# Layer 1's expert stage joins the conformer's program: no meeting of the engines between them, and the normed tiles are turned at other points of TensorE's order

## The chip, the cores and the metric

The kernel runs on one core of a Trainium2 chip. The time is the device time of one execution in microseconds; the figure for a kernel is the median of its runs. A profile of one execution stands beside it, with its own time.

## What is computed

Two layers over 256 latent tokens of width 1024. Layer 0 mixes tokens with a bidirectional state-space scan, layer 1 with a conformer convolution module. Behind each mixer stands the same mixture of experts. All of it is float32. What matters here is the joint of layer 1, in the reference's words:

```python
u = jax.nn.silu(layer_norm(u, ln_g, ln_b))
yl = u @ w_out + b_out
x = x + g1 * rms_norm(yl, norm_mix_post[i])
hl = rms_norm(x, norm_ffn_pre[i]) * (1 + sc2) + sh2
scores = jax.nn.sigmoid(hl @ router_w)
```

Then eight of 64 experts are chosen for each token (four of eight groups first), `y = (silu(h @ gate) * (h @ up)) @ down` is taken for each chosen pair, weighed and summed, a shared expert is added, and `x = x + g2 * rms_norm(f)` ends the layer.

## The kernel before

Tokens are cut into two tiles of 128 (`TT = 2`, index `t`), the width into eight chunks of 128 (`KD = 8`). The program is written by hand for each engine: a stage is a `Block` with one function for each of SyncE, TensorE, ScalarE and VectorE; each engine runs its own list in order, and semaphores tie the lists together. There is no planner: the order of the calls is the order of the work. At the end of a stage `release` (L129) clears the semaphores and makes all engines meet (L132); the next stage then starts on every engine.

**Layer 1's first stage**, `conformer` (L1771), ends with the output projection. `project_out(k, t)` (L1881) multiplies chunk `k` of tile `t` by `w_out`; a product of float32 with 512 columns shows as two records for each half of the width, so one call is four records of L1885. Chunks 0 to 3 of both tiles come first, then 4 to 7 of tile 0, then 4 to 7 of tile 1. The last chunk of a tile signals `out_done`.

**The helper `front`** (L922) is what stands between a mixer and its experts, in both layers. For each tile ScalarE (`square`, L958) and VectorE (`update`, L975) go back and forth: sum of squares of the projection (L962), its root, the gain and the addition to `x` (L988, L989), sum of squares of the new `x` (L966), its root, and the normed tile (L994), which signals `xn_ready`. TensorE's `turn(pe, t)` (L943) transposes that tile by eight products with the identity into PSUM (L946) and signals `ht_ps` after four and after eight. Then ScalarE writes four chunks of the turned tile with gain and offset (`turned_left`, L1006) and VectorE the other four (`turned_right`, L1010). For tile 0 this is done inside `square` and `update`; for tile 1 the expert stage does it as its first work. ScalarE handles tile 0 whole, its four turned chunks included, before it begins with tile 1. `first_tile` (L950) is TensorE's shared expert product of tile 0, `shared_in(..., 0, 32)` (32 products, 64 records of L1017), and its router product `logits` (16 records of L1024).

TensorE's list at the joint is

```python
            for t in range(TT):
                for k in range(4, KD):
                    project_out(k, t)
                    if t == 1 and k == KD - 2:
                        fr.turn(pe, 0)
            fr.first_tile(pe)
            fr.turn(pe, 1)
```

and then come the release and the meeting.

**The expert stage**, `moe` (L1109), starts with the turned chunks of tile 1, four steps of `logits` of tile 1, each waiting for one chunk of ScalarE and one of VectorE, a reduction of the router product (L1197), the sigmoid (L1361), a chain of small VectorE operations that choose the experts (L1415 to L1444), counts by TensorE (L1210 to L1216), and the last 36 records of tile 1's shared product. VectorE then ranks the experts by load and writes their numbers (L1476, `ids_ready`). SyncE, which has loaded fixed experts until then, reads the numbers and streams the other experts' weights (`load_gate_up_half`, L1037, and `load_down`, L1051), 3 MB for each expert, into six slots for gate and up and eight for down. A slot is filled again when the products that read it are done. At its start this stage loads the down weights of four experts (L1051 for `n` in 0 to 3) into the buffer that held `w_out`. The loop over 26 tiles of experts (two, three or four experts in one tile) gathers tokens (L1258), turns them (L1266), multiplies by gate and up (L1310), by down (L1343) and scatters (L1277).

Of the kernel before, what the change touches and what calls it, by code (L numbers as in the profile page):

```python
# [15 lines left out]
P = 128  # L16
D = 1024
KD = D // P
T = 256
# [116 lines left out]
def build(nc, a):  # L136

    with ExitStack() as ctx:
# [20 lines left out]
        with ExitStack() as s:  # L159
            m = moe_buffers(c, s, 0)  # L160
            ssd(nc, c, a, b, m)
            c.release()
            moe(nc, c, a, m, 0)
            c.release()
        with ExitStack() as s:
            f = conformer_buffers(c, s)
        with ExitStack() as s:
            m = moe_buffers(c, s, 1)
            conformer(nc, c, a, f, m)
            c.release()  # L170
            moe(nc, c, a, m, 1)
# [61 lines left out]
def ssd(nc, c, a, b, m):  # L233
# [48 lines left out]
    with nc.Block() as block:  # L282
# [81 lines left out]
        def _(pe):  # L364
# [215 lines left out]
            fr.first_tile(pe)  # L580
            fr.turn(pe, 1)
# [340 lines left out]
def front(c, a, m, layer):  # L922
# [78 lines left out]
    f.out_done, f.load, f.load_more, f.turn, f.first_tile, f.square, f.update = out_done, load, load_more, turn, first_tile, square, update  # L1001
# [107 lines left out]
def moe(nc, c, a, m, layer):  # L1109
# [37 lines left out]

    with nc.Block() as block:
        @block.sync
        def _(sp):  # L1150
            for n in range(4):
                load_down(sp, a, m, layer, n, n, m.dn_landed[n])
            for part in range(2):
                sp.wait_ge(sgu_ps, part + 1)
                load_gate_up_half(sp, a, m, layer, 5, 5, part, m.gu_landed[5])
            load_down(sp, a, m, layer, 5, 5, m.dn_landed[5])
            sp.wait_ge(ids_ready, 1)
            for g, tile in enumerate(plan):
                if g < FIXED // 2:
                    continue  # L1160
                n = tile.n
                own = range(before[g], before[g] + n)
                e = [sp.value_load(m.tab[0:1, col:col + 1], min_val=0, max_val=E - 1) for col in tile.cols]  # L1163
                for pair in range(0, n, 2):
                    for part in range(2):
                        for i in range(pair, pair + 2):
                            sp.wait_ge(gu_ps, 2 * home[own[i] - GU_SLOTS] + part + 1)
                            load_gate_up_half(sp, a, m, layer, own[i], e[i], part, m.gu_landed[own[i] % GU_SLOTS])
                if g == FIXED // 2:
                    sp.wait_ge(tab_ready, 1)  # L1170
                    load_down(sp, a, m, layer, 4, 4, m.dn_landed[4])
                if g == FIXED // 2 + 1:
                    sp.wait_ge(shared_done, 1)
                    load_down(sp, a, m, layer, DN_SLOTS - 1, behind_shared, m.dn_landed[DN_SLOTS - 1])
                for i, at in enumerate(own):
                    if at == DN_SLOTS - 1:
                        behind_shared = e[i]
                        continue
                    if at >= DN_SLOTS:
                        sp.wait_ge(y_ps, 2 * home[at - DN_SLOTS] + 2)  # L1180
                    load_down(sp, a, m, layer, at, e[i], m.dn_landed[at % DN_SLOTS])
            sp.dma_start(m.bc[:, 0, :], bc_row(a, (3, 9)[layer])).then_inc(m.bc_landed, 16)
            pairs = overflow_pairs(sp, m)
            spill.load(sp, pairs)
            end.move(sp)

        @block.tensor
        def _(pe):
            for k in range(4):
                pe.wait_ge(h2_act, k + 1)  # L1190
                pe.wait_ge(h2_dve, k + 1)
                mm = logits(pe, c, m, 1, (k,))
            mm.then_inc(lg_half, 1)
            shared_in(pe, c, m, 1, 0, 2)
            pe.wait_ge(lg_sb, 1)
            for t in range(TT):
                mm = pe.matmul(pa[:, 1, E * t:E * (t + 1)], half[:, P * t:P * (t + 1)], c.cst[:, C_TWO:C_TWO + E], start=True, stop=True)  # L1197
            mm.then_inc(lg_ps, 1)
            shared_in(pe, c, m, 1, 2, 4)

            pe.wait_ge(scores, 1)
            for t in range(TT):
                for k in range(KD):
                    mm = pe.transpose(pa[:, 2 * t + k // 4, P * (k % 4):P * (k % 4 + 1)], c.hT[:, k, P * t:P * (t + 1)], ident)
                mm.then_inc(h_back, 1)
            shared_in(pe, c, m, 1, 4, 14)

            pe.wait_ge(chosen, 1)
            cb = m.rb[:, 0]
            pe.matmul(pt[:, 3, 0:E], m.tub[:], cb[:, 0, :], start=True, stop=True)  # L1210
            pe.matmul(pt[:, 3, E:2 * E], m.tub[:], cb[:, 1, :], start=True, stop=False)
            pe.matmul(pt[:, 3, E:2 * E], m.oneb[:], cb[:, 0, :], start=False, stop=True)
            for t in range(TT):
                mm = pe.matmul(pt[0:E, 3, 2 * E:2 * E + 1], cb[:, t, :], m.oneb[:, 0:1], start=t == 0, stop=t == TT - 1)
            for t in range(TT):
                mm = pe.matmul(pt[0:E, 3, 3 * E:4 * E], m.oneb[:, 0:E], cb[:, t, :], start=t == 0, stop=t == TT - 1)  # L1216
            mm.then_inc(cum_ps, 1)
            shared_in(pe, c, m, 1, 14, 16).then_inc(sgu_ps, 1)
            shared_in(pe, c, m, 1, 16, 32).then_inc(sgu_ps, 1)

            def turn_parts():

                pe.wait_ge(parts, 1)
                turned = pa[0:E, 1, :].bitcast(BF16)
                for n in range(4):
                    for t in range(TT):
                        pe.transpose(turned[:, P * (2 * n + t):P * (2 * n + t + 1)], m.rb[:, 1 + n, t, :], m.idb[:])
                pe.matmul(pa[0:E, 3, 402:403], m.tub[0:E, 0:E], m.nbb[:], start=True, stop=True).then_inc(tr_ps, 1)

            def tables():  # L1230

                pe.wait_ge(tr_sb, 1)
                pe.wait_ge(oh_ready, 1)
                for t in range(TT):
                    pe.matmul(pa[:, 2, NB * t:NB * (t + 1)], m.trb[:, t, :], m.oh[:], start=True, stop=False, skip_group_check=True)
                    pe.matmul(pa[:, 2, NB * t + E:NB * (t + 1)], m.negb[:], m.jm[:], start=False, stop=True, skip_group_check=True)
                for n in range(3):
                    for t in range(TT):
                        at = NB * n + (TT * NB if t == 0 else 0)
                        pe.matmul(pa[:, 2 + t, at:at + NB], m.trb[:, 2 + 2 * n + t, :], m.oh[:], start=True, stop=True)  # L1240
                pe.matmul(pa[0:1, 3, 3 * NB:4 * NB], m.pixb[0:E, :], m.oh[:], start=True, stop=True)
                pe.matmul(pa[0:1, 3, 4 * NB:4 * NB + 1], m.nbb[:], m.oneb[0:E, 0:1], start=True, stop=True).then_inc(tab_ps, 1)

            def shared_out():

                for t in range(TT):
                    for h in range(2):
                        for j in range(2):
                            mm = pe.matmul(pa[:, 2 * t + h, :], sact[:, t, P * j:P * (j + 1)], sdw[:, j, 512 * h:512 * (h + 1)], start=False, stop=False, skip_group_check=True)  # L1249
                mm.then_inc(shared_done, 1)  # L1250

            def gather(g):

                pe.wait_ge(s_ready, g + 1)
                for h in range(2):
                    for part in range(2):
                        for t in range(TT):
                            mm = pe.matmul(pt[:, 1 + h, :], m.sr[:, t, :], m.hr[:, part, t, 512 * h:512 * (h + 1)],  # L1258
                                           start=part + t == 0, stop=part + t == 2)
                    mm.then_inc(x_ps, 1)  # L1260

            def turn(g):

                pe.wait_ge(x_sb, 2 * g + 2)
                for k in range(KD):
                    mm = pe.transpose(pt[:, 1 + k // 4, P * (k % 4):P * (k % 4 + 1)], X[:, P * k:P * (k + 1)], ident)  # L1266
                    if k % 4 == 3:
                        mm.then_inc(xt_ps, 1)

            def scatter(g, banks):  # L1270

                pe.wait_ge(y_lo, 2 * g + 2)
                if g == 0:
                    pe.wait_ge(wb_ready, 1)
                for t, h in banks:
# [852 lines left out]
```

## Time and profile before

| what | us |
|---|---|
| median of three runs | 1610.68 |
| lowest and highest of the three | 1609.15, 1612.43 |
| the profiled execution's own time | 1608.33 |
| its span, first to last instruction | 1606.5 |
| TensorE busy (matmul) | 1475.3 (92% of the span) |
| VectorE busy | 660.7 (41%) |
| ScalarE busy | 411.3 (26%) |
| weights read from memory | 526.45 MB, 329 GB/s over the span |

A profile's times count from the first instruction. PE is TensorE's products, PEld its weight loads, DVE VectorE, ACT ScalarE, SPq SyncE's queue of transfers. A row of a timeline is: start, duration, engine, line, operation, what it writes from what, shape, count, and in brackets how long the engine stood idle before it and what ended that. In a table by stretches the column PEclk is the granted clock of TensorE: 1.00 is 2.4 GHz, 0.50 is 1.2 GHz.

### The profile page before, as it was taken

How to read it: one execution, taken by the hardware profiler on the slowest of the kernel's cores; microseconds unless marked ns; L12 is line 12 of the kernel's file. 1: busy time of each engine (PE TensorE's matmuls, PEld its weight loads, DVE VectorE, ACT ScalarE, POOL GpSimd, SP SyncE). 2: the span in 40 equal slices, each digit the busy share in tenths (PEclk: the TensorE clock that was granted, in tenths of full speed). 3: DMA queues.
4: the chain of work that ended last, by engine and by line, in shares of the span. 5: the costliest groups of instructions: out<-in, count | busy, mean ns of one | idle time of the engine just before them, and what ended most of it. 6: DMA issues, size and time to landing. Idle time of an engine off the chain costs nothing. (4 is left out here: it accounts for less than half of the span.)

```text
span 1606.5 us, 21313 instructions
## 1 busy us (share of the span) xinstructions
PE 1475.3 (92%) x8060; PEld 776.6 (48%) x8060; DVE 660.7 (41%) x1344; ACT 411.3 (26%) x725; POOL 3.7 (0%) x6
## 2 busy tenths in 40 slices
PE   4999999999998999999989848998999999998974
PEld 2655656566564444444434317746444444443431
DVE  2677877778344222222222216835422222222221
ACT  3333333334132222222212111033211222121211
POOL 0000000000000000000000000000000000000000
PEclk9999999999999999999999978999999999999997
DMA  9766577536546999999999966484699999999994
GB/s 375 286 265 244 212 265 274 220 124 240 230 189 250 407 421 421 421 422 421 421 421 420 420 281 275 112 325 169 271 406 422 421 420 422 421 421 420 420 420 203
DMA packets 76642, 530.01 MB, mean 330 GB/s; under 512 B 8869, under 2 KB 12389, under 8 KB 17530
## 3 DMA queue, kind: packets, MB, share of 16 engines
q1 hardware_dynamic: 76538, 528.62, 81.3%
q8 instruction: 66, 1.08, 0.3%
q14 instruction: 38, 0.31, 0.1%
HBM read 526.45 MB, written 2.14 MB: 329 GB/s over the span
## 5 line engine op out<-in xcount | busy, mean ns | idle before, releaser
L1310 PE MATMUL pt<-gu,bc 128*32 128x512 f32 (+1 forms) x1600 | 263.2, 609 | 41.6 <-DMA gu<-in_gate_up 21.2
L395 PE MATMUL pa<-hT,gu 128*128 128x512 f32 (+1 forms) x512 | 196.6, 539 | 1.9 <-ACT hT L624 1.9
L1310 PEld LDWEIGHTS pt<-gu,bc 128*32 128x32 f32 (+1 forms) x1600 | 80.2, 122 | 215.3 <-issue 212.9
L1523 DVE TENSOR_REDUCE wsl<-pt 64x1 f32<-64x3 f32 (+2 forms) x128 | 20.3, 158 | 391.4 <-PE pt L1288 388.9
L1310 PE MATMUL pt<-guy,bc 128*64 128x512 f32 (+1 forms) x384 | 147.8, 611 | 4.2 <-DMA gux<-in_gate_up 4.2
L1310 PE MATMUL pt<-gux,bc 128*64 128x512 f32 (+1 forms) x320 | 147.9, 616 | 0.0
L395 PEld LDWEIGHTS pa<-hT,gu 128*128 128x128 f32 x512 | 96.5, 190 | 90.1 <-issue 86.3
L1537 DVE TENSOR_TENSOR ys<-pt,ys 128x512 fp32r<-128x512 f32 x104 | 71.9, 692 | 164.4 <-ACT ys L1394 164.4
L1277 PE MATMUL pa<-ys,st 128*128 128x512 f32 x416 | 122.9, 418 | 5.7 <-DVE ys L1537 5.7
L1385 ACT ACTIVATE sg<-pt 128x256 f32<-128x256 f32 x52 | 20.0, 384 | 386.1 <-PE pt L1310 386.1
L1258 PE MATMUL pt<-hr,sr 128*128 128x512 f32 x416 | 109.7, 406 | 6.4 <-DVE sr L1095 3.3
L1343 PE MATMUL pt<-dn,actT 128*64 128x512 f32 (+1 forms) x576 | 109.4, 597 | 1.7 <-DMA dn<-in_down 1.7
L1394 ACT CAST ys<-pt 128x512 fp32r<-128x512 f32 x104 | 60.9, 585 | 163.4 <-PE pt L1343 163.4
L1369 ACT COPY bc<-pt 128x512 f32<-128x512 f32 x104 | 61.0, 586 | 155.4 <-PE pt L1258 155.4
L1343 PE MATMUL pt<-hT,actT 128*32 128x512 f32 (+1 forms) x288 | 100.1, 639 | 0.0
L1277 PEld LDWEIGHTS pa<-ys,st 128*128 128x128 f32 x416 | 70.7, 188 | 58.2 <-issue 38.8
L226 DVE SCALAR_TENSOR_TENSOR conv_out<-bc,vec,conv_out 128x512 f32<-128x512 f32 (+1 forms) x128 | 87.7, 685 | 4.5
L1258 PEld LDWEIGHTS pt<-hr,sr 128*128 128x128 f32 x416 | 74.5, 189 | 20.8 <-DVE sr L1095 3.6
L1310 PEld LDWEIGHTS pt<-guy,bc 128*64 128x64 f32 (+1 forms) x384 | 41.6, 129 | 80.1 <-issue 80.1
L1492 DVE COPY bc<-pt 128x512 f32<-128x512 f32 x50 | 34.6, 692 | 94.3 <-PE pt L1266 94.3
L1343 PE MATMUL pt<-dnz,actT 128*32 128x512 f32 (+1 forms) x160 | 63.7, 634 | 10.4 <-DMA dny<-in_down 10.4
L1343 PE MATMUL pt<-dny,actT 128*32 128x512 f32 (+1 forms) x128 | 63.6, 644 | 0.0
(350 smaller groups left out, 1780.1 us busy)
## 6 DMA issues: line engine op xcount, KB each, us to landing
gu<-in_gate_up SPq DMA_DIRECT2D x176, 1024.0 KB, 25.9
dn<-in_down SPq DMA_DIRECT2D x64, 1024.0 KB, 26.9
guy<-in_gate_up SPq DMA_DIRECT2D x40, 1024.0 KB, 26.1
gux<-in_gate_up SPq DMA_DIRECT2D x40, 1024.0 KB, 26.7
hT<-in_down SPq DMA_DIRECT2D x32, 1024.0 KB, 26.9
dn<-in_ada_rest SPq DMA_DIRECT2D x28, 1024.0 KB, 16.7
gu<-in_w_in SPq DMA_DIRECT2D x7, 3072.0 KB, 11.0
dnz<-in_down SPq DMA_DIRECT2D x16, 1024.0 KB, 26.3
```

Of the source, the lines that this page charges most:

```text
L226: ins = dve.scalar_tensor_tensor(out=out, in0=at(tap), scalar=w(tap), in1=out, op0=ALU.mult, op1=ALU.add)
L395: mm = pe.matmul(out[:, 0:2 * T - t0], w[:, k, :], c.hT[:, k, t0:2 * T], start=k == 0, stop=k == KD - 1)
L1258: mm = pe.matmul(pt[:, 1 + h, :], m.sr[:, t, :], m.hr[:, part, t, 512 * h:512 * (h + 1)], start=part + t == 0, stop=part + t == 2)
L1277: mm = pe.matmul(pa[:, 2 * t + h, :], m.st[:, g % 2, P * t:P * (t + 1)], m.ys[:, part, 512 * h:512 * (h + 1)], start=g + part == 0, stop=F ...
L1310: mm = pe.matmul(pt[rows, 0, :], XT[:, k, rows], m.gu[own[i] % GU_SLOTS][:, 512 * k:512 * (k + 1)], start=k == 0, stop=k == KD - 1)
L1343: mm = pe.matmul(pt[rows, 3 - h, :], scaled[:, j, rows], m.dn[own[i] % DN_SLOTS][:, cols], start=j == 0, stop=j == 1)
L1369: signal(act, act.copy(X[:, 512 * h:512 * (h + 1)], pt[:, 1 + h, :]), x_sb, 2 * g + h + 1)
L1385: signal(act, act.activation(m.sg[:, 0:F], pt[:, 0, 0:F], ACT.Silu), silu_done, g + 1)
L1394: act.copy(m.ys[:, 0, 512 * h:512 * (h + 1)], pt[:, 3 - h, :]).then_inc(y_hi, 1)
L1492: signal(dve, dve.tensor_copy(XT[:, 4:8, :].rearrange("p k s -> p (k s)"), pt[:, 2, :]), xt_dve, g + 1)
L1523: dve.tensor_reduce(m.wsl[rows, :], pieces[rows, i, :], AX.X, ALU.add).then_inc(wsl_ready, 1)
L1537: dve.tensor_tensor(m.ys[:, 1, cols], pt[:, 3 - h, :], m.ys[:, 0, cols].bitcast(F32), ALU.subtract).then_inc(y_lo, 1)
```

## The change

Three things. `moe` no longer opens a block of its own but returns its four engine functions; `experts_alone` wraps them in a block for layer 0, and `conformer` calls them at the ends of its own engine functions, so that layer 1 has no release and no meeting there. Where the meeting was, waits stand: SyncE for both tiles' `out_done`, ScalarE for the third and VectorE for the fourth `ht_ps`. In the conformer the first tile is turned behind the last projection chunk and not ahead of it. The second tile is turned inside the first tile's shared product, after 30 of its 32 products and ahead of its router product. Layer 0 keeps its order (`ahead` is 32).

```diff
@@ build @@
-            moe(nc, c, a, m, 0)
+            experts_alone(nc, moe(c, a, m, 0))
             c.release()
...
             conformer(nc, c, a, f, m)
-            c.release()
-            moe(nc, c, a, m, 1)
@@ front @@
-    def first_tile(pe):
+    def first_tile(pe, ahead):
         pe.wait_ge(ht_act, 4)
         pe.wait_ge(ht_dve, 4)
         pe.wait_ge(m.sgw_landed, 32)
-        shared_in(pe, c, m, 0, 0, 32)
+        shared_in(pe, c, m, 0, 0, ahead)
+        if ahead < 32:
+            turn(pe, 1)
+            shared_in(pe, c, m, 0, ahead, 32)
         pe.wait_ge(m.w_landed, 16)
         logits(pe, c, m, 0)
+        if ahead == 32:
+            turn(pe, 1)
@@ ssd @@
-            fr.first_tile(pe)
-            fr.turn(pe, 1)
+            fr.first_tile(pe, 32)
@@ moe @@
-def moe(nc, c, a, m, layer):
+def moe(c, a, m, layer, fr=None):
...
+    def sync(sp):
+        if fr:
+            sp.wait_ge(fr.out_done, TT)
+        for n in range(4):
+            load_down(sp, a, m, layer, n, n, m.dn_landed[n])
...
+    def scalar(act):
         ch = Chain(act, r_act)
+        if fr:
+            act.wait_ge(fr.ht_ps, 3)
         for k in range(4):
             signal(act, turned_left(act, c, m, 1, k), h2_act, k + 1)
...
+    def vector(dve):
         ch = Chain(dve, r_dve)
+        if fr:
+            dve.wait_ge(fr.ht_ps, 4)
         for k in range(4):
             signal(dve, turned_right(dve, c, m, 1, k + 4), h2_dve, k + 1)
@@ conformer @@
+    experts = moe(c, a, m, 1, fr)
...
             fr.load_more(sp)
+            experts.sync(sp)
...
                 for k in range(4, KD):
                     project_out(k, t)
-                    if t == 1 and k == KD - 2:
-                        fr.turn(pe, 0)
-            fr.first_tile(pe)
-            fr.turn(pe, 1)
+            fr.turn(pe, 0)
+            fr.first_tile(pe, 30)
+            experts.tensor(pe)
...
             fr.square(act)
+            experts.scalar(act)
...
             fr.update(dve)
+            experts.vector(dve)
```

## Rows read from the trace of the kernel before

**Rows 1.** The chain that ended last, in order of time: start, us, what.
```profile
1106.97 0.47 ACT hT L1006
...
1354.12 1.83 SPq L1037
```

**Rows 2.** Stretches: length, busy time (count) by engine, PEclk, DMA share, GB/s.
```profile
1130.20:1134.00 3.80, 3.80 (x25) 1.59 (x21) 1.16 (x8) 0.00 (x0) 0.00 (x0) 1.00 0.03 11
1194.00:1565.00 371.00, 350.25 (x2096) 159.47 (x2096) 94.09 (x220) 81.09 (x154) 0.00 (x0) 0.99 1.01 421
```

**Rows 3.** Timeline at the joint, first tile: projection, norm, turn, turned chunks.
```profile
1073.64 15.61 PE L1885 MATMUL pa<-dn,cvs 128*128 128x512 f32 x36
...
1084.20 1.02 ACT L962 ACTIVATE bc<-pa 128x1024 f32<-128x1024 f32 x1 [15.28 <-PE pa L1885]
...
1090.84 0.75 DVE L994 TENSOR_SCALAR hT<-x,mnrm 128x1024 f32<-128x1024 f32 x1
...
1091.65 1.09 PE L946 MATMUL pt<-cst,hT 128*128 128x128 f32 x8 [2.40 <-DVE hT L994]
1092.41 1.93 ACT L1006 ACTIVATE hT<-pt,adac 128x128 f32<-128x128 f32 x4 [1.86 <-PE pt L946]
...
1092.58 3.38 PE L1885 MATMUL pa<-dn,cvs 128*128 128x512 f32 x4
1092.86 1.75 DVE L1010 TENSOR_SCALAR hT<-pt,adac 128x128 f32<-128x128 f32 x4 [1.26 <-PE pt L946]
```

**Rows 4.** The same timeline further on: shared product, second tile, meeting, expert stage.
```profile
1095.75 7.55 PE L1017 MATMUL pt<-hT,gux 128*128 128x128 f32 x64
...
1096.05 1.02 ACT L962 ACTIVATE bc<-pa 128x1024 f32<-128x1024 f32 x1 [1.72 <-PE pa L1885]
...
1102.39 1.28 ACT L973 ACT_TABLE_LOAD   x1
...
1102.67 0.75 DVE L994 TENSOR_SCALAR hT<-x,mnrm 128x1024 f32<-128x1024 f32 x1
...
1103.23 1.09 PE L1024 MATMUL pa<-hT,dnz 128*64 128x128 f32 x16
...
1104.25 1.09 PE L946 MATMUL pt<-cst,hT 128*128 128x128 f32 x8
1106.94 1.95 SPq L1051 DMA_DIRECT2D dn<-in_down  x4
1106.97 1.93 ACT L1006 ACTIVATE hT<-pt,adac 128x128 f32<-128x128 f32 x4 [3.08 <-PEq L132]
1107.39 1.75 DVE L1010 TENSOR_SCALAR hT<-pt,adac 128x128 f32<-128x128 f32 x4 [3.97 <-PEq L132]
```

**Rows 5.** Stretches of the joint, as in Rows 2.
```profile
1086.00:1089.00 3.00, 3.00 (x8) 1.14 (x6) 2.67 (x3) 0.16 (x1) 0.00 (x0) 1.00 0.92 367
1092.82:1096.24 3.42, 3.42 (x7) 1.50 (x6) 1.64 (x4) 1.60 (x5) 0.00 (x0) 0.50 0.00 0
...
1109.90:1113.30 3.40, 3.40 (x18) 3.40 (x18) 1.35 (x17) 2.03 (x4) 0.00 (x0) 0.50 1.02 431
1116.88:1117.97 1.09, 0.00 (x1) 0.00 (x1) 0.93 (x5) 0.00 (x0) 0.00 (x0) 1.00 1.05 443
1122.70:1124.26 1.56, 0.00 (x0) 0.00 (x0) 0.71 (x2) 0.60 (x1) 0.00 (x0) 1.00 0.79 252
1137.82:1139.47 1.65, 0.01 (x1) 0.00 (x0) 1.55 (x6) 0.00 (x0) 0.00 (x0) 1.00 1.08 432
1140.62:1144.02 3.40, 3.10 (x12) 2.20 (x11) 0.58 (x2) 1.54 (x3) 0.00 (x0) 0.50 1.00 412
```

**Rows 6.** Timeline of the expert stage's first steps.
```profile
1110.48 0.95 PE L1197 MATMUL pa<-cst 128*128 128x64 f32 x4
...
1118.41 4.29 PE L1017 MATMUL pt<-hT,gux 128*128 128x128 f32 x36
...
1132.99 4.96 SPq L1037 DMA_DIRECT2D gu<-in_gate_up  x4
```

More of the change, by code:

```diff
@@ L1000, in front @@
     f = Bag()
-    f.out_done, f.load, f.load_more, f.turn, f.first_tile, f.square, f.update = out_done, load, load_more, turn, first_tile, square, update
+    f.out_done, f.ht_ps, f.load, f.load_more, f.turn, f.first_tile, f.square, f.update = out_done, ht_ps, load, load_more, turn, first_tile, square, update
     return f
@@ L1146, in moe @@
     end = ffn_end(c, a, m, layer, moe_done)
+    def sync(sp):
[3 more added lines that the diff above has]
+            load_down(sp, a, m, layer, n, n, m.dn_landed[n])
+        for part in range(2):
+            sp.wait_ge(sgu_ps, part + 1)
+            load_gate_up_half(sp, a, m, layer, 5, 5, part, m.gu_landed[5])
+        load_down(sp, a, m, layer, 5, 5, m.dn_landed[5])
+        sp.wait_ge(ids_ready, 1)
+        for g, tile in enumerate(plan):
+            if g < FIXED // 2:
+                continue
+            n = tile.n
+            own = range(before[g], before[g] + n)
+            e = [sp.value_load(m.tab[0:1, col:col + 1], min_val=0, max_val=E - 1) for col in tile.cols]
+            for pair in range(0, n, 2):
+                for part in range(2):
+                    for i in range(pair, pair + 2):
+                        sp.wait_ge(gu_ps, 2 * home[own[i] - GU_SLOTS] + part + 1)
+                        load_gate_up_half(sp, a, m, layer, own[i], e[i], part, m.gu_landed[own[i] % GU_SLOTS])
+            if g == FIXED // 2:
+                sp.wait_ge(tab_ready, 1)
+                load_down(sp, a, m, layer, 4, 4, m.dn_landed[4])
+            if g == FIXED // 2 + 1:
+                sp.wait_ge(shared_done, 1)
+                load_down(sp, a, m, layer, DN_SLOTS - 1, behind_shared, m.dn_landed[DN_SLOTS - 1])
+            for i, at in enumerate(own):
+                if at == DN_SLOTS - 1:
+                    behind_shared = e[i]
+                    continue
+                if at >= DN_SLOTS:
+                    sp.wait_ge(y_ps, 2 * home[at - DN_SLOTS] + 2)
+                load_down(sp, a, m, layer, at, e[i], m.dn_landed[at % DN_SLOTS])
+        sp.dma_start(m.bc[:, 0, :], bc_row(a, (3, 9)[layer])).then_inc(m.bc_landed, 16)
+        pairs = overflow_pairs(sp, m)
+        spill.load(sp, pairs)
+        end.move(sp)
@@ L1148, in moe, with experts_alone @@
+    stage = Bag()
+    stage.sync, stage.tensor, stage.scalar, stage.vector = sync, tensor, scalar, vector
+    return stage
+def experts_alone(nc, experts):
     with nc.Block() as block:
@@ L1150, in _ @@
         def _(sp):
[L1151 to L1181, printed above, removed]
@@ L1195, in _ @@
[L1195 to L1205, printed above, removed]
@@ L1206, in _ @@
[L1206 to L1275, printed above, removed]
-                    for part in range(2):
-                        mm = pe.matmul(pa[:, 2 * t + h, :], m.st[:, g % 2, P * t:P * (t + 1)], m.ys[:, part, 512 * h:512 * (h + 1)],
-                                       start=g + part == 0, stop=False, skip_group_check=True)
-                return mm
@@ L1281, in slots @@
-            def slots(g, tile):
-                pe.wait_ge(sb_ready, g + 1)
-                for t in range(TT):
-                    pe.matmul(pt[:, 3, T:T + 3 * tile.n], m.sb[:, t, :], m.wb[:, t, :, tile.table], start=t == 0, stop=t == TT - 1)
-                st = pt[:, 3, 0:P].bitcast(BF16)
-                for t in range(TT):
-                    mm = pe.transpose(st[:, P * t:P * (t + 1)], m.sb[:, t, :], m.idb[:])
-                mm.then_inc(slot_ps, 1)
-            banks = [(t, h) for t in range(TT) for h in range(2)]
@@ L1346, in _ @@
-            pe.wait_ge(tab_ready, 1)
-            pairs = overflow_pairs(pe, m)
-            scatter(last, banks).then_inc(spill.free, 1)
-            spill.multiply(pe, pairs)
-            pe.matmul(pt[0:1, 0, 0:1], ident[:, 0:1], ident[:, 0:1], start=True, stop=True).then_inc(moe_done, 1)
-            end.turn(pe)
+            experts.tensor(pe)
         @block.scalar
         def _(act):
-            ch = Chain(act, r_act)
-            for k in range(4):
-                signal(act, turned_left(act, c, m, 1, k), h2_act, k + 1)
@@ L1413, in _ @@
-            dve.wait_ge(scores, 1)
-            rb = c.rows[:, R_RB + E * layer:R_RB + E * (layer + 1)].unsqueeze(1).broadcast_to([P, TT, E])
-            ch.link(dve.tensor_tensor(per_t(sel), per_t(sc), rb, ALU.add))
-            for n in range(2 * G):
-                ins = dve.max(m8[:, 8 * n:8 * n + 8], sel[:, 8 * n:8 * n + 8])
-                ch.post(ins) if n < 2 * G - 1 else ch.link(ins)
-            best = m8.rearrange("p (n j) -> p n j", j=8)
-            gs = msel[:, 0:16]
-            ch.link(dve.tensor_tensor(gs.unsqueeze(2), best[:, :, 0:1], best[:, :, 1:2], ALU.add))
@@ L1423, in _ @@
-            gst = gs.rearrange("p (t g) -> p t g", t=TT)
-            other, own = gst.unsqueeze(2).broadcast_to([P, TT, 8, 8]), gst.unsqueeze(3).broadcast_to([P, TT, 8, 8])
-            four = lambda ap: ap.rearrange("p (t g j) -> p t g j", t=TT, g=8)
-            before = c.cst[:, C_LT8:C_LT8 + 64].rearrange("p (g j) -> p g j", g=8).unsqueeze(1).broadcast_to([P, TT, 8, 8])
-            ch.post(dve.tensor_tensor(four(cmp), other, own, ALU.is_gt))
-            ch.link(dve.tensor_tensor(four(cmp2), other, own, ALU.is_equal))
@@ L1539, in _ @@
-            pairs = overflow_pairs(dve, m)
-            spill.place(dve, pairs)
-            end.add(dve)
+            experts.vector(dve)
 def overflow(c, a, m, layer):
@@ L1819, in _ @@
             fr.load_more(sp)
+            experts.sync(sp)
         @block.tensor
@@ L1933, in _ @@
             fr.square(act)
+            experts.scalar(act)
         @block.vector
@@ L2003, in _ @@
             fr.update(dve)
+            experts.vector(dve)
 def constants():
```

537 lines of the change are left out of this document (321 added, 216 removed).

## The prediction

> **What bounds the kernel now.** I read the chain that ended last first, in order of time. It goes through the joint by way of the second tile's turned chunks (ScalarE at 1106.97) and from there through TensorE, until SyncE's transfers take it over at 1354.12 [rows 1]. So the joint is on the path, but the stage that ends the run is bound by transfers. Hence the second look, at stretches: the transfers stand still from 1130.2 to 1134.0 (11 GB/s), and from 1194 to 1565 they run without a pause at 421 GB/s [rows 2]. The change moves no byte of that stream; it can gain only by starting it earlier. Its first load goes out at 1132.99 [rows 6], behind the router of both tiles. What is to be found is how much earlier the second tile's turned chunks come and what becomes of that up to this load. The third look is the timeline of the joint [rows 3, 4], the fourth the granted clock in it [rows 5].
>
> **The first tile.** Now 36 records of the projection end at 1089.25 (0.43 each), TensorE stands 2.40 us for the normed tile, turns it at 1091.65 and only then does the last chunk's four records, at 0.85 each, because its clock has fallen to 1.2 GHz [rows 3, 5]. With the turn behind them the four records follow at 0.43 and end at 1089.25 + 1.72 = 1090.97. The turn still waits for the normed tile and starts at 1091.65; its chunks are written until 1094.34 (ScalarE) and 1094.61 (VectorE) as before. For tile 0 nothing is gained; the idle time is now 0.7 us ahead of the turn and 1.9 us behind it (1092.74 to about 1094.7).
>
> **The second tile's norm** can begin when its projection is done and ScalarE is free. The first is now at 1095.96, then at 1091.0; the second is 1094.34. So ScalarE's square starts at 1094.4 and not at 1096.05, 1.65 earlier. From there to the end of L994 it takes 7.37 (1096.05 to 1103.42) [rows 4], so the tile is ready at 1101.8. Behind that chain ScalarE loads a table (1.28 at 1102.39, then 1100.7 [rows 4]), done by about 1102.2, before its next work comes.
>
> **The turn inside the product.** 64 records took 7.55, the first half microsecond of it at 1.2 GHz [rows 4, 5]; I take 7.3 for them at 2.4 GHz, 0.114 each. Sixty take 6.85: from 1094.7 to 1101.55. At full clock the turn then waits a little for the tile, until 1101.8. But the idle 1.9 us ahead of the product may cost the clock. In this profile it fell after idle times of 2.40 and 1.65 us and not after 1.56 and 1.09 [rows 3, 5]. 1.9 is on the side of those that cost it. The stretch at 0.50 in this place took 3.42 us [rows 5] and did the work of 1.7, so, with another like it, the product ends 1.7 later, at 1103.25, and the turn starts there. I take 1103.3 and keep 1101.8 as the other end.
>
> **The meeting** stands between the turn and the chunks: ScalarE starts 2.72 and VectorE 3.14 after the turn's start (1104.25 to 1106.97 and 1107.39 [rows 4]). Where no meeting stands, at tile 0, they start 0.76 and 1.21 after it [rows 3]. So VectorE starts at 1103.3 + 1.21 = 1104.5 and not at 1107.39: **2.9 us** earlier, of which 1.95 is the meeting and 0.95 the earlier turn. At full clock it is 4.4. Moved behind the turn are the last four records of the product (0.46) and 16 of the router product (1.09 [rows 4]): with the turn 2.6 us, done before the last turned chunk at 1.21 + 1.75 = 2.96. They are hidden; uncovered, they would cost at most 1.55. ScalarE's and VectorE's new waits are for the turn itself, which they need anyway.
>
> **SyncE's list** has the new wait for both projections ahead of the four down loads and of everything behind them. They go out near 1091 instead of 1106.94 [rows 4], into a time in which nothing moves (0 GB/s from 1092.82 to 1096.24 [rows 5]). I cost it at nothing; what follows on that queue waits for the second tile in any case.
>
> **The router.** The stretch at 0.50 from 1109.90 to 1113.30 came after the idle time that the meeting made [rows 5]; the reduction L1197 on the path takes 0.95 in it [rows 6], half of that at full clock: **0.5 us** gained, as TensorE has no such gap there any more. The rest of that stretch is work beside VectorE's choice of experts; done sooner, it leaves TensorE idle for about 1.09 + 0.75 = 1.8 us, where it now waits 1.09 [rows 5]. Then come 36 records on the path, now 4.29 at full clock [rows 6]. If the clock falls there, 1.7 us are lost, else nothing: that is the late next, and its ends are 0 and 1.7.
>
> Layer 0 keeps its instructions and order: nothing. The 1.65 us wait at 1137.82 and the stretch at 0.50 behind it [rows 5] stay as they are.
>
> **The sum and the median.** The edits give 2.9 + 0.5 = 3.4 us, 1.7 with a fall ahead of the 36 records. Against the profiled execution's own 1608.33 that is 1604.9 or 1606.6. This execution lies 2.35 under the median and 0.82 under the lowest run. I read that as luck with the clock: it paid nothing in its 36 records, where an idle time a little longer would have cost 1.7. The runs behind the median, I assume, mostly pay for such a fall already, so against 1610.68 I count 3.4: **1607.3**. If every run of before fell where the profiled one did, the median would lose only 1.7.
>
> The Trainium skill, "TensorE: Matmul & The Clock Gate", Part 1 (the HAM clock gate), says that the point at which the clock changes is not tied to the kernel's start and differs between runs of one kernel, and it advises against fitting a definite number of slow products. By that the falls are drawn anew in each run and the sum is 1607.3; without it, with the profiled falls taken as fixed, it is 1606.6 against the profiled execution and 1609.0 against the median. The spread of 3.3 us over three runs agrees with the Trainium skill; one profile cannot show it.
>
> **Rivals.**
> *Fewer falls.* At full clock in the first tile's product the turn is at 1101.8: 4.4 + 0.5 = 4.9, so 1605.8; if the fall at 1140.62 stays away too, up to 1.7 more, 1604.1. For it: 1.9 us is only 0.3 above an idle time that cost nothing [rows 5].
> *Falls that nothing had paid before.* The 36 records at half speed against a median without that: 1.7, so 1609.0. For it: 1.8 us of idle time is above 1.65.
> *The stream eats it:* the loads cannot start earlier, or end no sooner. 1610.7. Against it: they stand still before 1134.0 and run full from 1194 [rows 2].
> *Slower: the loads beside the second tile's norm.* Four transfers of 1 MB now run at about 1091 to 1102, while ScalarE and VectorE go back and forth on the second tile. If memory traffic stretches that chain from 7.37 to two and a half times that, 11.1 more, TensorE stands at the turn with the rest of the product and the router behind it: 1610.68 - 3.4 + 11.1 - 1.5 (the delay of the turn that is counted already) = 1616.9. The chain turns into a loss from 7.4 + 3.4 + 1.5 = 12.3 us on and into one of more than 0.2% from 15.5 on. Against it: the first tile's chain, 1084.20 to 1091.59, took 7.39 with 367 GB/s beside it [rows 3, 5], the second 7.37 with none.
> *The change not doing what it says* (a wait that comes with the former meeting's delay) would be the 1.95 us back: 1609.2.
>
> **Chances.** The main case 0.42, fewer falls 0.25, unpaid falls or the meeting's delay in another form 0.22, the stream eats it 0.05, slower 0.06. A change within 0.2% (3.2 us) is about what a measurement here cannot tell from none. The main case, at 3.4, lies almost on that line: I give 0.25 of its 0.42 to faster. Faster: 0.25 + 0.25 = 0.50. Same: 0.17 + 0.22 + 0.05 = 0.44. Slower: 0.06. The range goes from 1605.0 (fewer falls, 4.9, with part of the fall at 1140) to 1610.4 (almost nothing gained); it leaves out the deepest of the first rival, part of the stream's case and the slow one.
>
> **What would show it.** In the profile after: no row released by L132 in layer 1; four records of L1885 at 0.43 ahead of the turn; two idle times of TensorE around that turn, about 0.7 and 1.9 us; ScalarE's L962 for the second tile right behind its turned chunks; 60 records of the product, the turn, then four; the turned chunks of tile 2 starting 0.76 and 1.21 after that turn; the four down loads near 1091; the first stream load near 1129.6 if counted from the same start; and 421 GB/s up to the end. The idle time ahead of the counts near 1.8 us, and the clock behind it, tell the main case from its neighbours. I am wrong if the stream starts 3 us earlier and the end does not, if the second tile's norm takes clearly more than 7.4 us, or if TensorE waits at the turn for long.

## The result

The kernel after takes 1604.55 us (median of seven runs, 1603.10 to 1604.98), the kernel before 1610.68 (seven runs, 1609.15 to 1612.99). The ratio is 0.9961, with an interval of 0.9951 to 0.9970: faster by 6.13 us by the medians. That is 1.8 times the gain forecast, and the time is 0.45 below the low end of the range.

The profiled execution of after took 1604.59 us, with a span of 1602.5. It lies on its median, where that of before lay 2.35 under its own. The two profiled executions are 3.74 us apart, not 6.13. So two questions are to be answered: what the change does in the joint (the stretch from the first tile's first square to the first load of the stream behind the router), and where the rest comes from. A fall below is a stretch in which TensorE's granted clock went from 2.4 to 1.2 GHz.

The timeline of the joint in the kernel after (start, us, engine, line, operation, count, idle time before and what ended it), first tile to the second tile's turned chunks, as in [rows 3, 4]:

```profile
1072.48 20.33 PE L1913 MATMUL pa<-dn,cvs 128*128 128x512 f32 x47
...
1086.04 1.03 ACT L964 ACTIVATE bc<-pa 128x1024 f32<-128x1024 f32 x1 [15.12 <-PE pa L1913]
...
1092.84 2.18 SPq L1053 DMA_DIRECT2D dn<-in_down  x4
...
1093.49 1.09 PE L943 MATMUL pt<-cst,hT 128*128 128x128 f32 x8 [0.68 <-DVE hT L996]
1094.25 1.93 ACT L1008 ACTIVATE hT<-pt,adac 128x128 f32<-128x128 f32 x4 [1.86 <-PE pt L943]
...
1096.20 1.02 ACT L964 ACTIVATE bc<-pa 128x1024 f32<-128x1024 f32 x1
...
1096.55 8.56 PE L1019 MATMUL pt<-hT,gux 128*128 128x128 f32 x60 [1.97 <-ACT hT L1008]
...
1102.54 1.28 ACT L975 ACT_TABLE_LOAD   x1
...
1102.82 0.75 DVE L996 TENSOR_SCALAR hT<-x,mnrm 128x1024 f32<-128x1024 f32 x1
...
1104.95 1.04 PE L943 MATMUL pt<-cst,hT 128*128 128x128 f32 x8
1105.65 1.93 ACT L1008 ACTIVATE hT<-pt,adac 128x128 f32<-128x128 f32 x4 [1.61 <-PE pt L943]
...
1105.82 0.61 PE L1019 MATMUL pt<-hT,gux 128*128 128x128 f32 x4
1106.10 1.75 DVE L1012 TENSOR_SCALAR hT<-pt,adac 128x128 f32<-128x128 f32 x4 [2.53 <-PE pt L943]
...
1108.95 0.66 PE L1198 MATMUL pa<-cst 128*128 128x64 f32 x4
```

Here is the picture that was forecast: two idle times of 0.68 and 1.97 around the first tile's turn, ScalarE at the second tile right behind its turned chunks, 60 records of the product, the turn, then four. No row of the joint waits for L132. ScalarE starts 0.70 and VectorE 1.15 behind the turn at 1104.95, where before it was 2.72 and 3.14 [rows 4].

A little further on in the same timeline, the first load of the stream behind the router, as in [rows 6]:

```profile
1131.17 4.96 SPq L1039 DMA_DIRECT2D gu<-in_gate_up  x4
```

Stretches of the kernel after (length, busy time and count of PE, PEld, DVE, ACT, POOL, then PEclk, DMA share, GB/s): the idle time behind the turn, the product up to the second turn, the idle time ahead of the counts, the counts with the 36 records, the stretch that was at 0.50 from 1140.62 on in before [rows 5], and the stream:

```profile
1094.58:1096.55 1.97, 0.01 (x1) 0.03 (x1) 1.64 (x4) 1.84 (x5) 0.00 (x0) 1.00 0.96 403
1096.55:1104.95 8.40, 8.40 (x61) 8.40 (x61) 3.90 (x7) 3.81 (x8) 0.00 (x0) 0.80 0.93 394
...
1114.23:1116.14 1.91, 0.01 (x1) 0.00 (x0) 1.65 (x9) 0.00 (x0) 0.00 (x0) 1.00 0.00 0
1116.14:1120.87 4.73, 4.72 (x43) 4.44 (x43) 3.34 (x5) 0.00 (x0) 0.00 (x0) 1.00 0.54 165
...
1138.80:1142.20 3.40, 3.10 (x12) 2.22 (x11) 0.58 (x2) 1.54 (x3) 0.00 (x0) 0.51 0.95 386
...
1192.00:1563.00 371.00, 349.12 (x2100) 158.97 (x2096) 94.11 (x220) 81.09 (x154) 0.00 (x0) 1.00 1.01 421
```

The clock fell in the product (0.80 on the mean, between 2.4 and 1.2 GHz) and not ahead of the 36 records (1.00, and they take 4.29 as before). The later fall is still there (0.51). The stream runs at the same 421 GB/s [rows 2], only sooner.

The chain that ended last agrees. In this execution it goes from the first tile's turned chunks straight into the slowed product and from there into the turn. The second tile was ready at 1103.57 (1102.82 + 0.75) and waited for TensorE:

```profile
1096.55 8.56 PE pt L1019 x60
1105.11 0.87 PE pt L943 x8
```

**Three parts of a profile.** For every profile I cut the span at two rows, the first tile's first square and the first stream load behind the router (for before 1084.20 and 1132.99 [rows 3, 6]). Ahead of the joint and behind it all kernels here do the same work. "Around" is the execution's own time less its span.

| profile | own time | ahead | joint | behind | around |
|---|---|---|---|---|---|
| before | 1608.33 | 1084.20 | 48.79 | 473.51 | 1.83 |
| after | 1604.59 | 1086.04 | 45.13 | 471.33 | 2.09 |
| difference | -3.74 | +1.84 | -3.66 | -2.18 | +0.26 |

The change itself gives 3.66 us in the joint. The other two parts differ by some 2 us each, in instructions that the change does not touch, and nearly cancel in this pair. The part behind the joint can be cut once more, at SyncE's one load behind the last weights. First before's queue, then after's:

```profile
1561.61 2.13 SPq L1182 DMA_DIRECT2D bc<-ada_scr  x1
```

```profile
1559.77 2.14 SPq L1184 DMA_DIRECT2D bc<-ada_scr  x1
```

From the first load behind the router to this one it is 428.62 (1561.61 - 1132.99) and 428.60: the stream is as long as it was, and starts earlier. From there to the end of the span it is 44.89 and 42.73. In this tail stand 32 equal records of the last product with the down weights, in the chain at 6.58 before and 4.96 after:

```profile
1585.28 6.58 PE pt L1343 x32
```

```profile
1583.40 4.96 PE pt L1344 x32
```

So 1.62 of the 2.18 lie in these records.

### The profile page after: what moved, and what is told of

Same layout as the page of the kernel before. It is cut to its first block and busy times, and to the rows that moved or that the text cites. A ratio compares the mean times of both kernels' runs of the same rounds, so it can differ in the third digit from the quotient of the medians.

```text
span 1602.5 us, 21281 instructions
## 1 busy us (share of the span) xinstructions
PE 1473.5 (92%) x8060; PEld 776.4 (48%) x8060; DVE 660.7 (41%) x1344; ACT 411.3 (26%) x725; POOL 3.7 (0%) x6
## 3 DMA queue, kind: packets, MB, share of 16 engines
HBM read 526.45 MB, written 2.14 MB: 330 GB/s over the span
```

## The experiments

**The same two kernels again.** `before_again` and `after_again` are copies without an edit, sent with two kernels that do one half of the change each.

> The kernel of before, unchanged, for a second profile. I measure three stretches: the part ahead of the joint (to the first tile's first square, L962), the joint (from there to the first load of the stream behind the router) and the stream with the end (from that load to the last instruction); in the first profile 1084.2, 48.8 and 473.5 us. Theory J (the gain sits in the joint, and runs of before pay one more fall of the clock there than the profiled one did): a joint of 50 to 51 in this profile, with the 36 records at about 6.0 instead of 4.29. Rival S (the stream or the end became shorter by the change): joint 48.8 again, stream and end near 473.5 again. Rival U (chance in the unchanged parts): the part ahead of the joint differs from 1084.2 by 2 us or more and the other two are the same.

> The changed kernel, unchanged, for a second profile; the first has 1086.0 us ahead of the joint, 45.1 in the joint, 471.3 behind it. J: joint 44 to 47, depending on where the clock falls. S: 471.3 again behind the joint, clearly under every profile of before. U: the part ahead of the joint moves by 2 us and more between profiles of the same kernel; a time of about 1604.5.

Measured: the copy of before 1610.26 (11 runs), 1.0003 (0.9992 to 1.0013) of before. Its profile has 48.84 in the joint, not the 50 to 51 that would have borne out the forecast's assumption on the median, so before's 48.79 was no lucky draw there. The copy's first stream load goes out at 1133.19, its first square at 1084.35. The copy of after is 1607.01 (12 runs), 0.9982 (0.9972 to 0.9993) of the 1610.71 beside it: 3.70 faster. Its profile has 45.41 in the joint, but the clock fell in another place. TensorE's rows in it:

```profile
1096.71 6.94 PE L1019 MATMUL pt<-hT,gux 128*128 128x128 f32 x60 [1.96 <-ACT hT L1008]
1103.79 1.09 PE L943 MATMUL pt<-cst,hT 128*128 128x128 f32 x8
...
1115.55 5.78 PE L1019 MATMUL pt<-hT,gux 128*128 128x128 f32 x36
```

The same 1.96 us of idle time as in the profile of after, and this time the product takes 6.94 instead of 8.56, and the 36 records 5.78 instead of 4.29. In each of these two profiles the change pays one fall of 1.5 to 1.6 us, in the one place or the other.

**The order alone** keeps the release, the meeting and the block of its own, with the new order of TensorE:

```diff
...
                     project_out(k, t)
-                    if t == 1 and k == KD - 2:
-                        fr.turn(pe, 0)
-            fr.first_tile(pe)
-            fr.turn(pe, 1)
+            fr.turn(pe, 0)
+            fr.first_tile(pe, 30)
...
```

> Only the order of TensorE: the kernel of before with its meeting, the first tile turned behind the last projection chunk, the second inside the shared product. J: the second tile is turned about 1 us earlier and the meeting stays, so the joint is about 47.8 and the time 1 us under before, 1609.7. S: the time stays with before, since what shortened the stream is the meeting's absence. If the order carried most of the gain, the time would be near 1606.

Measured: 1609.65 (11 runs), 0.9999 (0.9988 to 1.0009): no change that can be told. The joint is 48.22. Its rows:

```profile
1104.32 1.09 PE L945 MATMUL pt<-cst,hT 128*128 128x128 f32 x8
...
1105.79 1.09 PE L1028 MATMUL pa<-hT,dnz 128*64 128x128 f32 x16
1108.47 1.97 SPq L1055 DMA_DIRECT2D dn<-in_down  x4
1108.50 1.93 ACT L1010 ACTIVATE hT<-pt,adac 128x128 f32<-128x128 f32 x4 [3.77 <-PEq L132]
1108.91 1.75 DVE L1014 TENSOR_SCALAR hT<-pt,adac 128x128 f32<-128x128 f32 x4 [4.65 <-PEq L132]
1109.47 2.03 PE L1028 MATMUL pa<-hT,dnz 128*64 128x128 f32 x16 [2.59 <-ACT hT L1010]
1111.43 1.22 PE L1021 MATMUL pt<-hT,gux 128*128 128x128 f32 x4
```

The same two steps of TensorE in the kernel before:

```profile
1107.95 1.78 PE L1024 MATMUL pa<-hT,dnz 128*64 128x128 f32 x16 [2.60 <-ACT hT L1006]
1109.65 1.03 PE L1017 MATMUL pt<-hT,gux 128*128 128x128 f32 x4
```

The turn comes 17.57 us into the joint instead of 20.05, but the meeting now waits for the work that was moved behind the turn as well: VectorE starts 4.59 behind the turn instead of 3.14, which takes 1.45 of the 2.48 us that the turn gains. Behind it TensorE needs 2.03 and 1.22 for the two steps that took 1.78 and 1.03 before. The granted clock is 0.50 in the whole of the first step here, and was 1.00 there. So of the 2.48 us 0.57 reach the stream.

**The meeting alone** taken away, TensorE in its old order:

```diff
                     project_out(k, t)
-            fr.turn(pe, 0)
-            fr.first_tile(pe, 30)
+                    if t == 1 and k == KD - 2:
+                        fr.turn(pe, 0)
+            fr.first_tile(pe, 32)
             experts.tensor(pe)
```

> Only the meeting taken away: the changed kernel with TensorE's old order (first tile turned ahead of the last chunk, second behind the first tile's shared product and router product). J: 1.95 us of the meeting and 0.5 of the router, a joint of about 46.3 and a time of 1608.2, or up to 2 us less if the idle time of the meeting was what cost runs of before another fall of the clock. S: stream and end near 471.3 as in the changed kernel, and a time of about 1606.

Measured: 1608.06 (12 runs), 0.9988 (0.9977 to 0.9999), 2.65 under before. Its rows:

```profile
1108.48 1.10 PE L943 MATMUL pt<-cst,hT 128*128 128x128 f32 x8
...
1109.69 1.75 DVE L1012 TENSOR_SCALAR hT<-pt,adac 128x128 f32<-128x128 f32 x4 [2.06 <-PE pt L943]
```

VectorE starts 21.25 into the joint (1109.69 - 1088.44) instead of 23.19: 1.94, the meeting. The joint is 47.97, with 36 records at 5.91 instead of 4.29; without those 1.62 it would be 46.35, which is 2.44 less than before: 1.94 for the meeting and 0.50 for the router. The median is 2.65 under before where that of `after_again`, on the same occasion, is 3.70 under it, with intervals that overlap. By the joints the meeting alone is worth 0.82 (48.79 to 47.97) against the change's 3.66 with a fall paid in both, and 2.44 against 4.94 (43.85 in `keep_clock` below) without one. So the meeting is about half of the gain at full clock. The rest comes with the order, which pays only once the meeting is gone.

**The down loads' place.** SyncE's four early loads wait for the second turn, as they did before the change in effect:

```diff
             sp.wait_ge(fr.out_done, TT)
+            sp.wait_ge(fr.ht_ps, 4)
         for n in range(4):
```

> One more wait on SyncE: the four down loads go out behind the second tile's turn, some 13 us later, at about the time they had in the kernel before. Theory J costs their early start at nothing: the joint stays 45.1 to 45.4, the second tile's norm chain 7.4, the time that of the changed kernel. A rival in which the early loads bring part of the gain (or slow the norm beside them): a joint or a chain that differs by 0.5 us or more.

> The changed kernel a third time. Theory J (the change is worth 3.4 to 3.7 us by the joint's rows, and its first measurement, 6.1 under before, drew fewer falls of the clock than its second, 3.7 under): a gain near 3.7 again, and a mean granted clock near 0.971 as in the second (0.9737 in the first). Rival C (the second measurement is the odd one): a gain near 6.

Measured: 1606.14 (12 runs), 0.9972 (0.9961 to 0.9984) of before, while a third copy of after, sent with it, is 1607.03 (12 runs), 0.9979 (0.9969 to 0.9989), 3.59 faster than the 1610.62 beside them. The joint with late loads is 45.44, with a fall at the 36 records (5.76), against 45.41 for `after_again`, which had its fall in the same place. By the joints the early loads bring nothing and cost nothing.

**No idle time ahead of the 36 records.** Sixteen of them go ahead of the wait for the chosen experts:

```diff
-        shared_in(pe, c, m, 1, 4, 14)
...
+            shared_in(pe, c, m, 1, 4, 16).then_inc(sgu_ps, 1)
+            shared_in(pe, c, m, 1, 16, 22)
...
-            shared_in(pe, c, m, 1, 14, 16).then_inc(sgu_ps, 1)
-            shared_in(pe, c, m, 1, 16, 32).then_inc(sgu_ps, 1)
...
+            shared_in(pe, c, m, 1, 22, 32).then_inc(sgu_ps, 1)
```

> Sixteen records of the second tile's shared product are moved from behind the counts into the idle 1.9 us ahead of them (layer 1 alone): 20 records stay behind. J says that the 36 records are on the path and that the idle time ahead of them is where the clock's fall comes from: the 20 take 2.4 instead of 4.3 (or 5.8 with a fall), the next step is then VectorE's second row, about 3.6 us behind the counts, so the joint shrinks by some 1.4 to 43.7 in a profile without a fall and by about 3 against one with it; the time is 1.5 to 2.5 under the changed kernel's. If these records were covered by VectorE anyway, nothing.

Measured: 1606.06 (11 runs), 0.9972 (0.9963 to 0.9981), joint 45.11, no less than the change's 45.13 (forecast 43.7 without a fall). TensorE's rows:

```profile
1115.28 2.50 PE L1019 MATMUL pt<-hT,gux 128*128 128x128 f32 x20
...
1119.71 3.53 PE L1266 MATMUL pt<-hr,sr 128*128 128x512 f32 x8 [1.93 <-DVE bc L1464]
```

The remaining 20 records end sooner, TensorE then stands 1.93 us for VectorE ahead of the first gather, and the gather takes 3.53 instead of 2.11. In this profile the product has paid as well (8.56), as in the profile of after, so the gather's fall is a second one and eats what the 16 records gave. The idle time has been moved, and here a fall stands behind its new place: the one that the forecast called the late next, one step further on.

**The product chunk by chunk.** TensorE takes each turned chunk as it comes, all 32 products stand ahead of the second turn, and the turn uses a bank that is free:

```diff
...
+            for n, k in enumerate((0, 4, 1, 5, 2, 6, 3, 7)):
+                pe.wait_ge(ht_act if k < 4 else ht_dve, k % 4 + 1)
+                for j in range(4):
...
+            logits(pe, c, m, 0)
+            turn(pe, 1)
+            return
```

> The first tile's shared product waits for its turned chunks one at a time (both tiles' turns go through the other two banks of PSUM), so that TensorE stands about 0.6 us ahead of it and not 1.96; its router product follows, then the second tile's turn. J: the fall inside the product stays away, the turn comes 17.6 us into the joint in every profile (18.9 with the fall, 17.6 without), and the time is up to 1 us under the changed kernel's. If the idle 1.96 us are not what makes the clock fall there, falls in the product remain.

Measured: 1607.00 (11 runs), 0.9981 (0.9972 to 0.9990). The joint of its profile is 43.85, without a fall: 64 records in 7.38 behind an idle time of 0.26, the turn 17.58 into the joint. By the joint it should be 1.3 to 1.6 better than the change. The median is that of `after_third` beside it (1607.03), so the runs do not show it; inconclusive. The profiled run, at 1602.52, is the lowest of the eleven and need not be typical.

**Products that keep the clock.** TensorE fills its three idle times with products of constants:

```diff
+        if layer == 1:
+            fill(pe, c, 3, 2)
         pe.wait_ge(ht_act, 4)
...
+        if layer == 1:
+            fill(pe, c, 2, 2)
         pe.wait_ge(chosen, 1)
...
+        if layer == 1:
+            fill(pe, c, 2, 3, 256)
         pe.wait_ge(sact_ready, 1)
...
```

> The changed kernel with products that nothing reads put into three idle times of TensorE in the joint: four records of 512 columns (1.7 us) ahead of the first tile's shared product, four ahead of the counts, six of 256 columns (1.3 us) ahead of the gather. Theory J: the falls of the clock in the joint follow these idle times, and one of them is paid in every profile so far, only at a changing place (product, 36 records or gather); filled, none is left up to the gather, the second tile is turned 17.6 us into the joint, the 36 records take 4.3, the joint is 43.7 (45.1 to 45.4 now), and the time about 1.4 us under the changed kernel's 1607.0. Rival (falls come from elsewhere, filling does nothing or delays): joint 45.1 or more.

Measured: 1604.59 (6 runs), 0.9959 (0.9944 to 0.9974) of the 1611.19 beside it. TensorE's rows, the fills at L1012:

```profile
1094.60 1.88 PE L1012 MATMUL pt<-cst 128*128 128x512 f32 x4
1096.73 6.94 PE L1027 MATMUL pt<-hT,gux 128*128 128x128 f32 x60 [0.24 <-issue]
...
1112.99 1.88 PE L1012 MATMUL pt<-cst 128*128 128x512 f32 x4
...
1115.49 4.29 PE L1027 MATMUL pt<-hT,gux 128*128 128x128 f32 x36
```

Product, 36 records and gather (2.11) are all at full clock in one execution, which no profile of the change has. The joint is 43.85 against 45.13 and 45.41, so the fall cost 1.3 to 1.6. That the idle times bring the falls fits this profile but is not proven by it: `chunks` left 1.91 us ahead of the 36 records and its profile has no fall either.

**The second tile's norm earlier.** On top of `chunks`, ScalarE's first square of tile 1 and VectorE's step behind it come ahead of the first tile's turned chunks, and the turn ahead of the last eight records of the product:

```diff
...
             if t == 0:
+                if early:
+                    first_square(1)
                 act.wait_ge(ht_ps, 1)
...
                 pe.wait_ge(ht_act if k < 4 else ht_dve, k % 4 + 1)
+                if n == KD - 1:
+                    turn(pe, 1)
...
```

> Chunk by chunk as in the earlier run, and ScalarE takes the second tile's first sum of squares and root ahead of the first tile's turned chunks; the turn stands ahead of the last of eight chunks of the product. If the second tile's norm chain is what sets the turn once the product does not, the normed tile is ready about 1.5 us earlier, the turn comes about 16.1 us into the joint (17.6 with chunks alone), and the joint is about 42.3 without a further fall, 43.9 with one. If the product still sets it, 17.6 again.

**All of it**: `early_square`, `more_ahead` and one fill ahead of the first gather.

> The last one together with the sixteen records moved ahead of the counts and six idle records ahead of the gather: the turn at 16.1, 20 records behind the counts, no fall at the gather; a joint of about 41, and a time of 1603 to 1604, 3 us and more under the changed kernel's. If each gain is eaten by a fall of the clock at the next idle time, the joint stays above 43.

Measured: `early_square` 1603.99 (7 runs), 0.9959 (0.9944 to 0.9973), joint 44.40 (forecast 43.9 with one fall) with the turn 16.18 into it and 36 records at 5.92, so one fall. Its profiled run, 1601.21, is the lowest of the seven. `joined` 1599.27 (5 runs), 0.9927 (0.9912 to 0.9942) of the same 1611.19. TensorE's rows in `joined`:

```profile
1114.99 2.50 PE L1052 MATMUL pt<-hT,gux 128*128 128x128 f32 x20
1117.32 1.46 PE L1037 MATMUL pt<-cst 128*128 128x256 f32 x6
1119.42 2.11 PE L1299 MATMUL pt<-hr,sr 128*128 128x512 f32 x8 [0.64 <-DVE bc L1499]
```

No fall is left in the joint, which is 41.34: 7.45 less than before and 3.8 less than after.

**A last pair** to see whether both figures stand: copies of after and of `joined`.

> The changed kernel a fourth time, since its first measurement (6.1 us under before, mean granted clock 0.974) and the next two (3.7 and 3.6, clock 0.971) do not agree. Theory J: 3.4 to 3.9 again, a joint of 45.1 or 45.4 in the profile, and the clock near 0.971. If 6 comes back, the gain differs between chips or loads, and the joint's rows do not hold all of it.

> The joined version a second time, on another occasion: a joint of 41.3 in the profile, which is 7.5 us under before's 48.8 and 3.8 to 4.1 under the changed kernel's. Its first measurement was 11.9 under before; if that too was a favourable draw, the second is 8 to 9 under before and 4 to 5 under the changed kernel.

Measured beside a before of 1609.79: after 1604.95 (8 runs), 0.9976 (0.9966 to 0.9986), 4.84 faster where 3.4 to 3.9 was expected, with the joint again at 45.13, and `joined` 1600.06 (6 runs), 0.9943 (0.9930 to 0.9956), its joint 41.35. So `joined` beats both kernels, by 9.7 to 11.9 us before and by 4.9 after. The joint explains 7.45 of the former; what else its medians hold is not shown.

## Why the prediction missed, step by step

**The first tile** went as forecast: nothing gained, idle 0.68 and 1.97 (forecast 0.7 and 1.9).

**The second tile's norm** started 10.16 into the joint (forecast 10.2) and took 7.37 us (1096.20 to 1103.57), as before, with 394 GB/s of loads beside it. That refutes the slower rival, and the costing of SyncE's loads at nothing holds (`late_down`).

**The turn** was slowed by a fall in the product, as taken: 18.91 into the joint, forecast 19.1. **The meeting** gave 1.99, forecast 1.95. Together VectorE's turned chunks come 3.13 earlier (23.19 to 20.06), forecast 2.9.

**The router** gave 0.53 (25.60 to 25.07 from VectorE's start to the first load), forecast 0.5, but the term was sized wrongly within: the reduction gave 0.29 (0.95 to 0.66), not half of 0.95. The other 0.24 lie ahead of it, between VectorE's last turned chunk and the reduction (1109.14 to 1110.48 before, 1107.85 to 1108.95 after).

**The 36 records** stayed at full clock in the profile of after, behind 1.91 us of idle time (forecast 1.8). In `after_again` they do not, and there the product did: that joint is the forecast's 4.9 without a fall in the product less 1.49 at the 36 records. The forecast held the two falls as separate rivals; four profiles of the change show one or the other. That its 3.4 met both kinds is in part luck.

So the sum for the joint, 3.4, measured 3.66 here and 3.38 in `after_again`, and the three later measurements of the change gave 3.70, 3.59 and 4.84. Taken together, their 32 runs have a mean of 1606.76, the 84 runs of before beside them 1610.40: 3.64 apart. With the seven and seven runs of the result it is 4.14 (1606.30 and 1610.44). Two of the three later medians are 1607.0, where the forecast was.

**The step that failed is the last, from the sum to the median of the runs:** 3.4 was forecast, 6.13 measured, while the joint gave 3.66. It has two parts. First, I assumed that the profile of before stood under its median because it had paid nothing in its 36 records and most runs do. Both profiles of before have these records at 4.29 and the joint at 48.79 and 48.84, so they give the assumption no support. The profiles differ in parts that the change does not touch: over the 15 profiles of all kernels here the part ahead of the joint varies from 1083.59 to 1088.44, the part behind it from 471.11 to 473.91. Second, the range came from cases of the joint alone. Its low end was the gain of 4.9 with part of another fall. It put the spread of a median over few runs, in the parts that the change leaves alone, at nothing, though single runs of one kernel were already 3.3 apart in the three runs shown.

The seven runs of the result lie 2.5 us under two later medians of the same kernel and 0.4 under the third, with only 1.88 between the lowest and the highest; twelve runs of a copy lie 6.13 apart. The mean granted clock of the seven is 0.9737; that of the three copies' runs is 0.9712, 0.9714 and 0.9729. The one profile of the seven has a fall in the joint like two of the copies, but 471.33 behind it, where the copies have 473.38, 473.54 and 473.19. The 32 records of the tail, 4.96 there, take 6.22, 5.94 and 6.22 in the copies, which is 1.0 to 1.3 of the 1.9 to 2.2. That the other six runs went the same way cannot be seen without their profiles, and why seven in a row should stays open. The medians of before on these occasions lie between 1609.79 and 1611.19, so it is after's seven that stand apart. The chip alone does not explain such a difference: `after_third` and `after_fourth` ran on the same one, 2.08 apart. The short part behind the joint is not the change's doing: `order_only`, with the meeting, has 471.53 there, and its median cannot be told from that of before.

**Where the clock falls** differed between profiles of the change: three of four pay in the product (8.56) and one at the 36 records (5.78). That agrees with the rule for which the prediction cites the Trainium skill, "TensorE: Matmul & The Clock Gate", Part 1 (the HAM clock gate): the point where the clock changes differs between runs of one kernel. For the joint of before two profiles showed the same places, so what I built on it, that the median of before already contained a fall at the 36 records, was not borne out.

**The rivals.** Fewer falls: its times, 1605.8 and 1604.1, lie on both sides of the measured median, but no profile of the change shows a joint without a fall; for the six runs without a profile it is not excluded. Falls unpaid before: the fall in the product was in the sum already, and no profile of the change has one at the 36 records on top of it. The stream eats it: the stream is 428.60 us long, as before, and ends 1.8 sooner by the profiles' own times even though the part ahead took 1.84 longer. The meeting's delay in another form: `order_only` shows it where a meeting is left, the change does not.

## What to carry to other kernels

Moving work behind a turn that stands ahead of a meeting gains little while the meeting still waits for that work: the order alone gave 0.57 us and taking the meeting away alone 2.44 without a fall, and both together 4.94 without a fall and 3.66 with one. Where an idle time of TensorE may cost clock, moving work into it can move the cost to the next gap, as in `more_ahead`; fill the gaps or close all of them (filled, the joint was 43.85 and not 45.13), and count falls in several profiles. A range for a time must hold the spread of a median in the parts that the change leaves alone. Two profiles may not show it: behind the joint those of before are 0.40 apart, the four of the change up to 2.21.

## What the hardware showed that I had not expected

The same idle time may cost the clock or not. Behind 1.96 to 1.97 us the product took 8.56 in three profiles of the change and 6.94 in the fourth; in three edited kernels with this order it took 8.56, 6.94 and 6.94 behind the same 1.96. Behind 1.90 to 1.91 the 36 records took 4.29 in some profiles of all these kernels and 5.76 to 5.92 in others. In the change's own profiles it was one of the two each time, never both and never none.

Kernels without layer 1's release have 1.99 to 2.14 us around their span, those with it 1.79 to 1.85. Some 0.2 us of the gain is so given back at the ends of the execution; what takes it stays open.
